# A hybrid encoder layer on one core: the feature-major units of its parts stage multiply both split halves of x in one 512-column matmul

### Which function is being tuned?

```
proj = h @ w_in[l]
(u_pool, z_ssd, xbc_ssd, dt_ssd, q_h, f_h, i_h, g_h, q_mem, gate_logits) = jnp.split(proj, split_at, axis=-1)
branches = (pool_mixer(u_pool, ...), ssd_mixer(z_ssd, xbc_ssd, dt_ssd, ...),
            hgrn2_mixer(q_h, f_h, i_h, g_h, ...), memory_attention(q_mem, mem, w_mem_kv[l]))
gates = jax.nn.sigmoid(gate_logits...)
merged = sum over n of gates[:, :, n] * (branches[n] @ w_branch[l, n])
h = layer_norm(ALPHA * h + merged @ w_o[l], ...)
```

### What does the change do?

xhi and xlo become the two halves of one tensor `xsplit`. A new function `dense_split` multiplies a feature-major unit of the parts: for each slice one matmul of 512 columns, wh against xhi and xlo side by side, and one of 256 columns, wl against xhi, which accumulates on the left half. A unit is then 32 matmuls in place of 48. The two column halves of a projection go to two banks, and in each bank the right half holds wh*xlo. So ScalarE copies the right halves of the bank pair to SBUF (`right`), and VectorE adds the left halves to them (`joined`); what worked on PSUM before (exponential, tanh, product) now works on the joined tile in SBUF. Projections alternate between bank pairs 0-1 and 2-3; POOL, VAL and what used bank 5 share bank 5; the small products of bank 3 go to bank 7, and o to bank 6. FGT's exponential moves from step u = 6 to u = 7 of ScalarE, QRY's tanh from u = 8 to 9, OGATE's from 14 to 15, ZG's from 18 to 19. The dense matmuls of POOL, VAL, the memory and the later stages stay.

The diff, cut to its core ("..." marks what is left out):

```diff
-    xhi = at("xhi", 0, [P, KT, S], f32r)
-    xlo = at("xlo", 16, [P, KT, S], f32r)
+    xsplit = at("x_split", 0, [P, 2, KT, S], f32r)
+    xhi, xlo = xsplit[:, 0, :, :], xsplit[:, 1, :, :]
...
+HALF_BANK = {QMEM: 0, FGT: 2, QRY: 0, XS: 2, BC: 0, OGATE: 2, ZG: 2, HALVES: 0}
...
+    def dense_split(pe, n, u, banks, kofs, first, last):
+
+        hi, lo = whi[u % SPLIT], wlo[u % SPLIT]
+        pe.wait_ge(lo_done, n + 1)
+        m = None
+        for t in range(2):
+            for k in range(UK):
+                wh, wl = (w[:, k * UC + t * P:k * UC + (t + 1) * P] for w in (hi, lo))
+                nc.tensor.matmul(banks[t][:, :].rearrange("p (a c) -> p a c", a=2), wh, xsplit[:, :, kofs + k, :],
+                                 start=first and k == 0, stop=False, skip_group_check=True)
+                m = nc.tensor.matmul(banks[t][:, 0:S], wl, xhi[:, kofs + k, :], start=False,
+                                     stop=last and k == UK - 1, skip_group_check=True)
+        m.then_inc(unit_used, 1)
+        return m
...
+                    elif h == VAL:
+                        pe.wait_ge(s["dec_ok"], 3 * p + 3)
+                    elif (h, p) != (FGT, 0):
+                        pe.wait_ge(s["join_ok"], joins(p, {FGT: QMEM, QRY: QMEM, XS: FGT, BC: QRY, OGATE: XS,
+                                                           ZG: OGATE, HALVES: BC}[h]) - (h == FGT))
...
+                elif h in (POOL, VAL):
+                    dense(pe, p * UP + n, n, bank[5], xhi, xlo, UK * j, j == 0, j == 1, True)
                 else:
-                    dense(pe, p * UP + n, n, bank[h % 3], xhi, xlo, UK * j, j == 0, j == 1, h in (POOL, VAL))
+                    dense_split(pe, p * UP + n, n, bank[HALF_BANK[h]:HALF_BANK[h] + 2], UK * j, j == 0, j == 1)
...
+            def right(out, h):
+
+                act.wait_ge(unit_used, half_count(p, h + 1))
+                b = HALF_BANK[h]
+                nc.scalar.activation(out, banks[:, b:b + 2, S:2 * S], ACT.Copy).then_inc(s["right_ok"], 1)
...
-                    nc.scalar.activation(qm[:, :, :], b3(0), ACT.Copy).then_inc(s["qm_ok"], 1)
+                    right(qm[:, :, :], QMEM)
...
+                if u == 7:
+                    act.wait_ge(s["join_ok"], joins(p, FGT))
+                    nc.scalar.activation(fr[:, :, :], fr[:, :, :], ACT.Exp).then_inc(s["f_exp"], 1)
                 if u == 6:
-                    act.wait_ge(unit_used, half_count(p, 3))
+                    act.wait_ge(s["y1_ok"], p + START)
                     act.wait_ge(s["kk_ok"], p + START)
-                    nc.scalar.activation(fr[:, :, :], b3(2), ACT.Exp).then_inc(s["f_exp"], 1)
+                    right(fr[:, :, :], FGT)
...
+                if u == 9:
+                    act.wait_ge(s["oss_ps"], p + START)
+                    act.wait_ge(s["join_ok"], joins(p, QRY))
+                    nc.scalar.activation(th[:, :, :], qq[:, :, :], ACT.Tanh, scale=0.5).then_inc(s["qt_ok"], 1)
...
+            def joined(out, h):
+
+                dve.wait_ge(s["right_ok"], joins(p, h))
+                b = HALF_BANK[h]
+                V.tensor_tensor(out, out, banks[:, b:b + 2, 0:S], ALU.add).then_inc(s["join_ok"], 1)
...
                 if u == 4:
 
+                    joined(qm[:, :, :], QMEM)
                     dve.wait_ge(s["ys_ok"], 2 * p + START)
                     step(V.tensor_copy(prm[:, :], par[:, p, :]))
...
                                         ALU.mult).then_inc(s["yp_ok"], 1)
+                    joined(fr[:, :, :], FGT)
                 if u == 7:
 
                     dve.wait_ge(s["f_exp"], p + 1)
...
+                    joined(qq[:, :, :], QRY)
+                if u == 9:
                     dve.wait_ge(s["qt_ok"], p + 1)
-                    lev_step(V.scalar_tensor_tensor(qq[:, :, :], th[:, :, :], 1.0, b3(0), ALU.add, ALU.mult), 1)
+                    lev_step(V.scalar_tensor_tensor(qq[:, :, :], th[:, :, :], 1.0, qq[:, :, :], ALU.add, ALU.mult), 1)
...
                 if u == 14:
                     conv(3)
+                    joined(gs[:, :, :], OGATE)
```

More of the change, by code:

```diff
@@ L72 @@
 NP = 28
+JOINED = (QMEM, FGT, QRY, XS, BC, OGATE, ZG)
+KV_BANK = (0, 1, 2, 0, 1, 2, 3, 4)
+HALF_BANK = {QMEM: 0, FGT: 2, QRY: 0, XS: 2, BC: 0, OGATE: 2, ZG: 2, HALVES: 0}
 QUADS = PAIRS // 2
@@ L220, in build_trunk @@
     wslot = at("wslot", 207.5, [P, 1])
-    bank = [nc.alloc_psum_tensor(f"bank{b}", [P, 512], f32) for b in range(8)]
+    banks = nc.alloc_psum_tensor("bank", [P, 8, 512], f32)
+    bank = [banks[:, b, :] for b in range(8)]
     def sem(name):
@@ L332, in build_trunk, with joins @@
     VC = 35
+    def joins(p, h):
+        return p * len(JOINED) + (JOINED.index(h) + 1)
     def unit_wait(i, per, b, u):
@@ L487, in _ @@
                 else:
-                    dense(pe, n if h > 1 else (4, 6)[j], n, bank[h % 3], mhi, mlo, UK * j, j == 0, j == 1, h >= 4)
+                    dense(pe, n if h > 1 else (4, 6)[j], n, bank[KV_BANK[h]], mhi, mlo, UK * j, j == 0, j == 1, h >= 4)
             if h == 2:
@@ L491, in _ @@
         pe.wait_ge(const_ok, N_CONST)
-        pe.wait_ge(mem_read, NH - 1)
+        pe.wait_ge(mem_read, 5)
         for j in range(2):
-            dense(pe, N_P0 + j, N_P0 + j, bank[0], xhi, xlo, UK * j, j == 0, j == 1, False)
+            dense_split(pe, N_P0 + j, N_P0 + j, bank[0:2], UK * j, j == 0, j == 1)
         pe.wait_ge(mem_read, NH)
@@ L563, in part @@
             mm(bank[5][:, :], later[:, :], ta[:, 1, :, :].rearrange("p h l -> p (h l)")).then_inc(s["dec_ps"], 1)
-            pe.wait_ge(s["qm_ok"], p + 1)
+            pe.wait_ge(s["join_ok"], joins(p, QMEM))
             pe.wait_ge(s["ys_ok"], 2 * p + START)
@@ L658, in part @@
             pe.wait_ge(s["cb_ok"], p + 1)
-            mm(bank[3][:, :], ones[:, :], osq).then_inc(s["oss_ps"], 1)
+            mm(bank[7][:, :], ones[:, :], osq).then_inc(s["oss_ps"], 1)
             pe.wait_ge(s["ysq_ok"], p + 1)
@@ L960, in _ @@
                 o = vmem[:, h - 4, :, :]
[L961 removed]
+            nc.scalar.activation(o, bank[KV_BANK[h]][:, :].rearrange("p (t c) -> p t c", t=2), ACT.Copy).then_inc(mem_read, 1)
             if h == 0:
@@ L1036, in _ @@
                 if u == 12:
-                    act.wait_ge(unit_used, half_count(p, 6))
-                    nc.scalar.activation(up[:, 2:4, 3:3 + S], b3(2), ACT.Copy).then_inc(s["up_ok"], 1)
+                    right(up[:, 2:4, 3:3 + S], BC)
                 if u == 13:
@@ L1060, in _ @@
                 if u == 18:
-                    act.wait_ge(unit_used, half_count(p, 9))
-                    nc.scalar.activation(zs[:, :, :], b3(2), ACT.Tanh, scale=0.5).then_inc(s["tz_ok"], 1)
+                    act.wait_ge(s["pt_ps"], p + 1 + START)
+                    right(prob[:, :, :], ZG)
                 if u == 19:
+                    act.wait_ge(s["join_ok"], joins(p, ZG))
+                    nc.scalar.activation(zs[:, :, :], prob[:, :, :], ACT.Tanh, scale=0.5).then_inc(s["tz_ok"], 1)
                     act.wait_ge(s["o_ps"], p + 1 + START)
-                    nc.scalar.activation(osq, bank[7][:, :], ACT.Square).then_inc(s["osq_ok"], 1)
+                    nc.scalar.activation(osq, bank[6][:, :], ACT.Square).then_inc(s["osq_ok"], 1)
                 if u == 20:
```

99 lines of the change are left out of this document (44 added, 55 removed).

### What does the profiler show before the change?

How to read it: one execution, slowest core, us unless ns; L and a number is a source line. 1 busy time by engine, 2 the same in 40 slices (tenths; PEclk the granted TensorE clock), 3 DMA queues, 4 the chain that set the end, 5 groups by cost and what they waited for, 6 DMA issues and landing times.

```text
span 2253.3 us, 32491 instructions
## 1 busy us (share of the span) xinstructions
PE 2213.6 (98%) x12776; PEld 1602.9 (71%) x12776; DVE 1160.6 (52%) x1461; ACT 691.6 (31%) x761; POOL 13.0 (1%) x28
## 2 busy tenths in 40 slices
PE   8999999999999999999999999999999999999996
PEld 8999999999988888888888954444444444444442
DVE  6457676666765445454556733333444444334435
ACT  4333334334344334333444411111111111111112
POOL 1000000000000000000000000000000000000000
PEclk9999999999999999999999999999999999999998
DMA  7444434444445555555656389999999999999996
GB/s 284 150 162 156 168 132 161 148 150 159 150 170 196 195 186 193 194 191 188 233 223 261 155 374 427 427 428 428 428 428 429 428 429 428 428 429 428 428 428 277
DMA packets 62180, 635.40 MB, mean 282 GB/s; under 512 B 7424, under 2 KB 7552, under 8 KB 10384
## 3 DMA queue, kind: packets, MB, share of 16 engines
q1 hardware_dynamic: 60192, 627.30, 69.6%
q0 software_dynamic: 752, 4.75, 0.5%
q10 hardware_dynamic: 1152, 2.10, 0.3%
HBM read 632.02 MB, written 2.10 MB: 281 GB/s over the span
## 4 chain that ended last, share of the span: by engine, by line
PE 77%; DMA 16%; DVE 4%; issue 2%; ACT 1%; SPq 0%; DVEq 0%; ACTq 0%
PE bank L305 26%; PE bank L273 20%; DMA wgu<-wgu 16%; PE bank L853 13%; PE bank L901 6%; PE bank L528 4%; PE bank L801 3%; PE bank L811 3%; DVE kk L1488 1%; DMA wdt_raw<-wdt 1%; DVE wlo L1225 1%; PE bank L834 0%; DMA raw<-units 0%; DVE wlo L1562 0%; PE bank L724 0%
## 5 line engine op out<-in xcount | busy, mean ns | idle before, releaser
L1225 DVE TENSOR_TENSOR wlo<-raw,whi 128x2048 fp32r<-128x2048 f32 x185 | 423.9, 2291 | 372.6 <-ACT whi L949 369.5
L949 ACT ACTIVATE whi<-raw 128x2048 fp32r<-128x2048 f32 x185 | 354.0, 1913 | 439.0 <-PE bank L305 320.0
L853 PE MATMUL bank<-wgu,xg 128*64 128x512 f32 x2048 | 448.7, 593 | 4.3 <-DMA wgu<-wgu 4.3
L853 PEld LDWEIGHTS bank<-wgu,xg 128*64 128x64 f32 x2048 | 145.7, 137 | 300.5 <-issue 282.0
L273 PE MATMUL bank<-xhi,whi 128*128 128x256 f32 x896 | 260.7, 291 | 2.3 <-DVE wlo L1225 2.3
L273 PE MATMUL bank<-xhi,wlo 128*128 128x256 f32 x896 | 253.6, 283 | 0.0
L273 PE MATMUL bank<-xlo,whi 128*128 128x256 f32 x896 | 253.5, 283 | 0.0
L901 PE MATMUL bank<-wd,eactT 128*64 128x512 f32 x1024 | 226.8, 596 | 0.0
L1742 DVE SCALAR_TENSOR_TENSOR eact<-eth,bank 128x256 f32<-128x256 f32 x32 | 13.5, 421 | 364.8 <-issue 193.1
L305 PE MATMUL bank<-whi,xhi 128*128 128x512 f32 x512 | 199.9, 390 | 0.0
L305 PE MATMUL bank<-whi,xlo 128*128 128x512 f32 x512 | 199.4, 389 | 0.0
(11 more groups left out here) (364 smaller groups left out, 3395.5 us busy)
## 6 DMA issues: line engine op xcount, KB each, us to landing
wgu<-wgu SPq DMA_DIRECT2D x128, 2048.0 KB, 21.6
raw<-units SPq DMA_DIRECT2D x204, 1024.0 KB, 4.8
wd<-wd SPq DMA_DIRECT2D x64, 2048.0 KB, 18.7
raw<-units SPq DMA_DIRECT2D x6, 512.0 KB, 6.9
stage<-units SPq DMA_DIRECT2D x2, 1024.0 KB, 13.1
h<-xtok POOLq DMA_DIRECT2D x2, 1024.0 KB, 8.5
out<-acc SPq DMA_DIRECT2D x3, 512.0 KB, 2.6
stage<-units SPq DMA_DIRECT2D x2, 512.0 KB, 9.4
```

The lines of the kernel that those rows point to most:

```text
L853: mi = nc.tensor.matmul(bank[3][CAP * j:CAP * j + CAP, :], buf[:, 4 * c + k, CAP * (2 * half + j):CAP * (2 * half + j + 1)], wgu_t[c][:, j ...
L949: nc.scalar.activation(whi[u % SPLIT][:, :], raw[u % RAW][:, :], ACT.Copy).then_inc(hi_done, 1)
L1225: V.tensor_tensor(wlo[u % SPLIT][:, :], raw[u % RAW][:, :], whi[u % SPLIT][:, :].bitcast(f32), ALU.subtract).then_inc(lo_done, 1)
```

### How fast was the old version?

| | us |
|---|---|
| median of 3 runs | 2257.55 |
| profiled execution, whole time | 2255.07 |
| profiled execution, span from first to last instruction | 2253.3 |
| opening, keys and values of the memory | 0 to 114 |
| QMEM of part 1 and the four parts | 114 to about 636 |
| merge of the branches (with the end of part 4 in it) | 620 to about 1060 |
| output projection, router, experts | to the end |

### What did the forecast say?

The prediction took TensorE to set the pace in the parts, with VectorE having about 40 us to spare per part. Costs of 14.4 + 1.5 less savings of 9.85 gave +6.05 us, median 2263.6, range 2255 to 2272.

### Faster or slower?

The edit cost 0.63% of the run time.

The changed kernel takes 2272.06 us (median; 2271.32 to 2272.57) beside 2257.66 us of the kernel before on the same chip: 1.0063 times as long, 95% interval 1.0051 to 1.0075. The forecast was 2263.6 us, slower, with a range of 2255 to 2272: the sign is right, but the time is 8.5 us above the forecast, 0.06 us beyond the upper end of the range, and the loss of 14.4 us is more than twice the 6.05 that the sum gave.

What follows compares the result with a forecast made beforehand.

Steps and rivals of the forecast that it cites:

- The hole: Ahead of XS0 in every part: FGT's exponential queues behind the third dec exponential, XS0 starts 3.6 us late, 14.4 us in all.
- The clock: Slower rival: the granted clock falls in the hole ahead of XS0, 1.1 to 2.5 us each, 2268 to 2274; chance 0.15.
- the savings: What TensorE keeps from split units: 45 x 0.21 = 9.45 us plus 4 x 0.1 from OGATE1, 9.85 in the sum.
- QMEM's join: At VectorE's step 4 it moves lo(5) by 0.6 us, so FGT1 starts 0.5 us late; parts 2 to 4, 1.5 us.
- s: TensorE time saved per split unit by the wide matmul: 0.16 to 0.22 us, taken as 0.21; bounds 0 and 0.48.
- 0.339: Faster rival: the wide matmul hides more weight load; a pair at 0.339 us decides the sign, up to 2251.4; chance 0.10.
- a second run that costs a start: Slower rival: the wide matmul's second run of columns costs a start, so TensorE saves nothing: 2273, halfway 2269; chance 0.11.
- 0.04 per unit: Estimate of a split unit's saving from the skill's distance for an isolated matmul; makes the sum about +14 us.
- The moved tanh: The moved tanh steps on ScalarE stand ahead of VectorE's use by the length of a `lo`; no cost in the sum.
- the rival without the hole: Faster rival: the exponential is ready by about 288 and QRY1 keeps its saving: -9.2 us, 2248.4; chance 0.08.
- VAL0, VAL1, FGT0: VAL0 has 0.08 us of margin; OGATE's join uses up VAL1's margin at no cost; FGT0's 0.78 us idle time stays.
- OGATE1's saving: Lost ahead of VAL0 in all parts but for 0.1 us each, 4 x 0.1 in the sum.

Runs made afterwards that it cites:

- the reordered kernel before: The kernel before with only FGT's exponential moved behind the third dec exponential: 2280.44 us beside 2258.63 (1.0098).
- The filled hole: The changed kernel with 14 matmuls of 512 columns added between QRY1 and XS0, where TensorE waits: 2265.26 us beside 2258.63 (1.0030).
- the first experiment: The changed kernel with FGT's exponential moved ahead of the third dec exponential in ScalarE's step 7: 2251.96 us beside 2258.63 (0.9970).
- the half-filled hole: The changed kernel with 7 matmuls of 512 columns added between QRY1 and XS0: 2268.22 us beside 2257.92 (1.0047).
- the last experiment: The first experiment's kernel with QMEM's join behind lo(5), QRY's tanh back in step 8 and VectorE's product ahead of lo(9): 2250.97 us beside 2257.92 (0.9968).
- the undone wide matmul: The first experiment's kernel with each 512-column matmul done as two of 256, bank pairs and joins kept: 2260.07 us (1.0008).

### Why was the prediction off by 8.5 us?

**The hole: right, to a hundredth.** XS0 was to start 299.65 - 289.38 = 10.27 us behind the third `dec` matmul (the earlier trace rows and the sum in the prediction); in the changed kernel it is 302.64 - 292.36 = 10.28, and within 0.01 us of that in the other parts. The Trainium skill, "Perfetto Trace Analysis", section Tensor Engine Instruction (MATMUL, LD_WEIGHTS), has ScalarE and VectorE as strict first-in-first-out engines. The trace agrees: ScalarE stood idle for 5.24 us with the exponential queued behind, though its input was ready 5.7 us before the `dec` matmul released it.

**The clock: the step that failed.** The forecast's sum has no term for the clock. The prediction named its fall as a rival, with 0.15 and 1.1 to 2.5 us per hole, and placed a hole of 3.8 us between the 1.23 us stall that the clock had survived and the 5 us of light work that it had not the earlier trace rows; it then took the side of the short stall as the likelier, without a row for that. (That the light work left TensorE mostly empty isn't in the earlier trace rows, which show it busy for all of the 5 us; the trace has matmuls of 16 and 32 columns there, which start 0.11 us apart.) Measured: the clock fell in all four holes here and in all four of the reordered kernel before, with XS0 1.4 to 2.4 us longer each time in this one. The rival's price was right (7.6 to 7.7 us, which with the sum of 2263.6 gives 2271.2), and its chance was far too low. The filled hole shows the rest of the forecast by itself: 6.63 us over the kernel before, and 6.49 in the stage, where the sum gave 6.05. That this is so near is partly luck. XS0 stood 295.99 - 289.38 = 6.61 us behind the third `dec` matmul before and 10.28 after, so the hole came as forecast, 4 x 3.67 = 14.7 us, but the savings were then 14.7 - 6.5 = 8.2 in place of 9.85, and the 1.5 us for QMEM's join weren't due: two errors that nearly cancel.

**What a unit saves: right sign, on average a tenth to a fifth too large.** s was put at 0.21, and 0.17 to 0.19 was measured, a mean over units that differ (XS0 saves 0.21 in one part of the first experiment and 0.10 in the others). In the middle of XS0 and XS1 pairs stand at 0.345 to 0.36, within the forecast's bounds, so neither rival about the pair held (0.339, or a second run that costs a start). From the Trainium skill's "TensorE: Matmul & The Clock Gate", section Back-to-back issue gap, the prediction had worked out 0.04 per unit as an estimate, by a distance that the section gives for an isolated matmul and not for a stream of them. The trace disagrees with 0.04, since 45 x 0.04 = 1.8 us would have been left of the 8.38 that undoing the wide matmul cost.

**QMEM's join: wrong.** 1.5 us were charged and nothing was due. lo(5) did end later, but its margin was read against FGT1's displayed start, and a first matmul behind the `dec` step starts on the page up to 0.4 us before it can go on (0.63 us to the second matmul, where a pair's first step is 0.23). I should have read the second matmul.

**The moved tanh: wrong, but hidden.** "Ahead of VectorE's use by the length of a `lo`" is true: the tanh ends before lo(9) does (in the first experiment's kernel at 299.31, against 301.13). I looked at the wrong wait. The product behind it had moved past lo(9) as well, and TensorE's first level waits for the product. In the changed kernel the hole gave it time, as it did in the filled one (6.44 us from XS0 to XS1); without the hole it costs 0.7 us per part. So the rival without the hole, -9.2 us in the stage, came out at -6.37, and at -9.60 once the tanh was back.

**VAL0, VAL1, FGT0: right.** OGATE1 to VAL0 takes 7.01 us in place of 7.08, so 0.07 of OGATE1's saving is left where the prediction had 0.1. lo(14) ends at 344.16 + 2.28 = 346.44 and VAL0 starts at 346.59, its margin used up and no more; lo(15) ends at 350.70 + 2.28 = 352.98 and VAL1 starts at 353.22, so its join costs nothing, as forecast. The 0.78 us ahead of FGT0 is unchanged:

```profile
268.46 0.47 PE L292 MATMUL bank<-x_split,whi 128*128 128x512 f32 x1 [0.78 <-DVE wlo L1254]
```

**What is left over.** The profiled executions differ by 2271.32 - 2255.07 = 16.25 us, 2 us more than the stage. 1.71 us of it is a stall in the output projection at 1207.22, released by a `lo`, which the kernel before doesn't show, the first experiment has with 1.42 us and the filled hole with 2.04. Why it comes and goes wasn't tried.

### What carries over to other kernels?

When a step moves on an engine that works in order, look for the first instruction ahead of it that waits for another engine: a 0.6 us activation put behind such a wait cost 20 us here, and putting it ahead of that wait turned a loss of 14 us into a gain of 6. A hole on TensorE has two prices, its length and what the clock costs behind it; where the trace doesn't show a stall of that length with the clock kept, put the second into the sum. Judge whether a unit comes late by the start of its second matmul, between kernels whose first matmul is equally wide, and follow a moved step through to the engine that consumes its last product.

### What was not expected of the hardware?

The granted clock fell to 0.50 in 8 of 8 holes of 3.49 to 3.71 us, in 1 of 4 of 2.02 to 2.10 us, and it fell while TensorE was still idle or just after: in the half-filled hole 0.35 us after XS0 had begun. Even a stall of 1.31 us, with some 1.1 us of the router's small matmuls (64 columns) behind it, was followed by a fall in the profiles of the last experiment and of the undone wide matmul; in the other seven profiles, the kernel before and the first experiment among them, the same stall of 1.30 or 1.31 us with the same matmuls was not. The last experiment's timeline and window:

```profile
1273.78 0.43 PE L786 MATMUL bank<-router,before 128*128 128x64 f32 x2 [1.31 <-DVE router L1697]
```

```profile
1275.03:1278.45 3.42, 3.42 (x18) 3.42 (x18) 3.22 (x7) 0.00 (x0) 0.00 (x0) 0.50 0.12 48
```

What decides between a fall and none for the shorter stalls stays open.
